# Moving the VectorE evictions between the convolution's taps in the front of an eight-head layer

## What was changed

The table of places is rewritten. The order of the insertions on VectorE stays the same (gate 1, pair 1, product 1, gate 2, pair 2, ... gate 10), and so do all instructions, their number and the programs of the other engines. Most insertions move to an earlier tap: gate 2 from tap 28 of channel tile 0 to tap 19, pair 2 from tap 9 to tap 4 of tile 1, gate 6 from tap 26 to tap 18 of tile 2. Gate 5 goes from tap 3 of tile 2 to tap 27 of tile 1, and gate 7 from tap 3 of tile 3 to tap 26 of tile 2; gate 8 moves from tap 8 of tile 3 to tap 4.

```diff
     CONV_BESIDE = {
-        (0, 4): ("gate", 1), (0, 13): ("in", 1), (0, 17): ("product", 1), (0, 28): ("gate", 2),
-        (1, 9): ("in", 2), (1, 13): ("product", 2), (1, 18): ("gate", 3), (1, 26): ("gate", 4),
-        (2, 3): ("gate", 5), (2, 17): ("in", 3), (2, 21): ("product", 3), (2, 26): ("gate", 6),
-        (3, 3): ("gate", 7), (3, 8): ("gate", 8), (3, 15): ("gate", 9), (3, 23): ("gate", 10)}
+        (0, 4): ("gate", 1), (0, 13): ("in", 1), (0, 17): ("product", 1), (0, 19): ("gate", 2),
+        (1, 4): ("in", 2), (1, 8): ("product", 2), (1, 11): ("gate", 3), (1, 19): ("gate", 4), (1, 27): ("gate", 5),
+        (2, 10): ("in", 3), (2, 14): ("product", 3), (2, 18): ("gate", 6), (2, 26): ("gate", 7),
+        (3, 4): ("gate", 8), (3, 12): ("gate", 9), (3, 20): ("gate", 10)}
```

## What the kernel has to compute

```python
def conformer_conv(u, dw_w, dw_b, ln_g, ln_b, w_proj):
    a, gate = jnp.split(u, 2, axis=-1)
    z = a * jax.nn.sigmoid(gate)
    z = causal_dwconv(z, dw_w) + dw_b
    z = jax.nn.silu(layer_norm(z, ln_g, ln_b))
    return z @ w_proj

def second_block(...):
    h = rms_norm_2(x, norm1_g[l])
    proj = h @ w_in[l]
    (q, k_c, v_c, k_s, v_s, k_w, v_w, g_nsa, u_conv, g_merge) = jnp.split(proj, split_points, axis=-1)
    y_attn = nsa_attention(...) @ w_attn_br[l]
    y_conv = conformer_conv(u_conv, ...)
    g_a, g_b = jnp.split(jax.nn.sigmoid(g_merge), 2, axis=-1)
    x = x + (g_a * y_attn + g_b * y_conv) @ w_out[l]
    ...
```

## Baseline

| | before |
|---|---|
| median of 3 runs | 1952.14 us (1951.98 to 1954.52) |
| the profiled execution, own time | 1951.35 us |
| its span in the trace | 1948.5 us |
| granted TensorE clock, mean | 0.997 of full speed |
| busy share of the span: PE, PEld, DVE, ACT, POOL | 98%, 80%, 49%, 37%, 38% |
| ScalarE rounding of one unit (line 385) | 1060 ns mean |
| GpSimd low part of one unit (line 390) | 2407 ns mean |
| one tap on VectorE (line 1764) | 744 ns mean |

### One profiled run, no edit

The page is one execution under the profiler, slowest core; times in us unless marked ns, Lnnn a source line. Parts: engine busy times, 40 slices in busy tenths (PEclk is TensorE's granted clock), DMA queues, the critical chain, the costliest instruction groups (busy, mean ns, idle before and its releaser), DMA issues.

```text
span 1948.5 us, 22610 instructions
## 1 busy us (share of the span) xinstructions
PE 1919.2 (98%) x9030; PEld 1550.2 (80%) x9030; DVE 951.3 (49%) x1643; ACT 725.9 (37%) x1179; POOL 738.6 (38%) x313
## 2 busy tenths in 40 slices
PE   9999999999999999999999999999999999999998
PEld 7777888888886777888888888777767888888887
DVE  6662554441026555264444005796676765555202
ACT  6553422222244444332222224335664333333221
POOL 2333244444441222414444443343212444444442
PEclk9999999999999999999999999999999999999999
DMA  4522223222231222312223232322111222232222
GB/s 162 171 66 76 65 89 97 97 97 97 98 119 55 88 95 89 101 51 97 98 94 97 95 105 87 119 87 76 44 44 55 98 88 97 98 98 98 97 98 86
DMA packets 52151, 178.59 MB, mean 92 GB/s; under 512 B 5680, under 2 KB 5824, under 8 KB 51792
## 3 DMA queue, kind: packets, MB, share of 16 engines
q1 hardware_dynamic: 45776, 164.09, 25.5%
q10 hardware_dynamic: 6272, 13.07, 2.0%
HBM read 175.00 MB, written 6.33 MB: 93 GB/s over the span
## 4 chain that ended last, share of the span: by engine, by line
PE 87%; DVE 8%; ACT 2%; DMA 1%; issue 1%; POOL 1%; SPq 0%; DVEq 0%; ACTq 0%
PE bank L410 24%; PE bank L412 24%; PE bank L411 24%; DVE bank L1764 3%; PE bank L1394 2%; PE bank L1379 1%; PE bank L1147 1%; PE bank L1141 1%; PE bank L1142 1%; PE bank L1837 1%; PE bank L854 1%; PE bank L909 1%; DVE tmp L1059 1%; PE bank L1357 1%; PE bank L1050 1%
## 5 line engine op out<-in xcount | busy, mean ns | idle before, releaser
L390 POOL TENSOR_TENSOR wlo<-raw,whi 128x1024 fp32r<-128x1024 f32 x284 | 683.4, 2407 | 1168.0 <-ACT whi L385 1167.9
L385 ACT ACTIVATE whi<-raw 128x1024 fp32r<-128x1024 f32 x286 | 303.0, 1060 | 834.7 <-PE bank L412 811.4
L410 PE MATMUL bank<-hh,whi 128*128 128x512 f32 x1384 | 543.4, 393 | 5.5 <-DVE gsig L1720 3.0
L412 PE MATMUL bank<-hh,wlo 128*128 128x512 f32 x1384 | 538.8, 389 | 0.0
L411 PE MATMUL bank<-hl,whi 128*128 128x512 f32 x1384 | 538.7, 389 | 0.0
L410 PEld LDWEIGHTS bank<-hh,whi 128*128 128x128 f32 x1384 | 259.8, 188 | 69.3 <-issue 10.7
L412 PEld LDWEIGHTS bank<-hh,wlo 128*128 128x128 f32 x1384 | 259.8, 188 | 54.4
L411 PEld LDWEIGHTS bank<-hl,whi 128*128 128x128 f32 x1384 | 259.9, 188 | 53.3 <-issue 0.5
L523 DVE TENSOR_TENSOR tmp<-bank,rs 128x512 f32<-128x512 f32 x155 | 106.0, 689 | 241.3 <-PE bank L412 227.1
L410 PE MATMUL bank<-fh,whi 128*128 128x512 f32 x496 | 192.9, 389 | 0.0
L411 PE MATMUL bank<-fl,whi 128*128 128x512 f32 x496 | 192.9, 389 | 0.0
(11 more groups left out here) (282 smaller groups left out, 2413.9 us busy)
## 6 DMA issues: line engine op xcount, KB each, us to landing
raw<-stream SPq DMA_DIRECT2D x307, 512.0 KB, 3.4
bias_scratch<-rel_scratch ACTq DMA_DIRECT2D x1, 4096.0 KB, 18.5
biasB<-bias_scratch ACTq DMA_DIRECT2D x16, 256.0 KB, 2.8
w<-w_in ACTq DMA_DIRECT2D x2, 1024.0 KB, 5.9
out<-y ACTq DMA_DIRECT2D x8, 256.0 KB, 2.1
x<-x_in SPq DMA_DIRECT2D x3, 512.0 KB, 9.2
x<-x_in SPq DMA_DIRECT2D x2, 256.0 KB, 5.6
cst<-consts_in SPq DMA_DIRECT2D x1, 448.0 KB, 4.6
```

The costliest lines, as they stand in the source:

```text
L385: e.activation(slot[u][0][:, :], raw[u % 2][:, :], ACT.Copy).then_inc(*w_hi.done(u))
L390: e.tensor_tensor(slot[u][1][:, :], raw[u % 2][:, :], slot[u][0][:, :].bitcast(F32), ALU.subtract)\
L410: e.matmul(o, wh, h, start=first, stop=False)
L412: return e.matmul(o, wl, h, start=False, stop=last)
```

## Forecast, written ahead of the run

TensorE was taken to bound the stretch at 5.44 us a unit, idling three times; stalls and slow restarts sum to 5.3 us, 1952.1 - 5.3 = 1946.9, with a trifle taken back 1947.0 us, range 1945.6 to 1949.2.

## Timing with the edit

New time over old: 0.9966, so close to no change.

| | before | changed |
|---|---|---|
| median | 1952.14 us (5 runs, 1951.14 to 1954.52) | 1945.87 us (5 runs, 1945.00 to 1947.21) |
| ratio, 95% interval | | 0.9966 (0.9954 to 0.9977) |
| the profiled execution, own time, span | 1951.35 us, 1948.5 us | 1945.43 us, 1943.5 us |
| the stretch, from the transposes after zg 1 to the sums of the convolution | 93.17 us | 88.00 us |
| TensorE's waits in it for an eviction or a low part | 4.3 us, 3 times | none |

The kernel is faster by 0.34%, and the interval is clear of no change. The stretch runs from 1240.77 to 1333.94 us in the trace before and from 1241.74 to 1329.74 us in the trace after. First the page of the changed kernel: the busy shares, the chain of work that ended last, and the group of matmuls that begins every product. The same group in the kernel before stands behind it.

The account below looks back on a forecast made before the run.

Parts of the forecast that it names:

- The sum of the stalls: TensorE's three idle waits in the stretch plus the slow units after them: together 5.3 us, taken off 1952.1 us.
- three stalls of 1.59, 0.45 and 2.85 us: TensorE's waits before gate 3 (1.59 us), gate 5 (0.45 us) and gate 8 (2.85 us), which the new table should remove.
- slow restarts: The units right after the three stalls run 0.12, 0.14 and 0.16 us long; this was counted as gain too.
- a trifle: A small unpriced part of the gain that a later rounding may take back; the forecast was put at 1947.0 us.
- The first stall: Before gate 3, 1.59 us: gate 2's late eviction on VectorE delays its sigmoid, gate 3's weight rounding and GpSimd's low part.
- The walk through the new table: Stepping through the new taps: every eviction comes 1 to 4 us after its unit's end, so VectorE should not wait.
- VectorE's end would stay off the path: Behind the taps VectorE waits 4.75 us for cmp 1, so TensorE's gain should carry on through the following units.
- The other side: An earlier insertion meets an unfinished unit or late sigmoid, holding later evictions back: 1950 us, or 1952; within 0.13, slower 0.02.
- the 2.85 us stall: TensorE's wait before gate 8 for gate 6's late eviction; 8 taps earlier should bring that eviction ahead of the need.

## Looking back

### Why the prediction was right about the stretch and missed outside it

**The main cause.** The change is faster because TensorE, the engine that bounds this stretch, no longer idles in it for VectorE's late evictions. The stretch from the transposes after zg 1 to the sums of the convolution shrank from 93.17 to 88.00 us in the trace, and to 87.99 us in a second trace of the changed kernel: 5.2 us. The medians fell by 6.3 us in the first set of runs and by 5.5 us in a second. With one eviction alone, gate 6's, put back late in the changed table, 5.1 of the 5.2 us were lost again.

**The sum of the stalls.** The prediction added three stalls of 1.59, 0.45 and 2.85 us and the slow restarts of 0.12, 0.14 and 0.16 us behind them, 5.3 us, and expected a trifle of it back. Measured: 5.17 and 5.18 us. (Its subtraction slipped by 0.1 us: 1952.1 - 5.3 is 1946.8 and not 1946.9.) The first stall was read correctly as one that began on VectorE though the trace named GpSimd: with gate 2 evicted 5.9 us sooner against the start of the stretch, the rounding behind its sigmoid waited for TensorE alone.

**The walk through the new table.** It said that each eviction would come 1 to 4 us after its unit, that gates 8 and 9 would be out 0.6 to 1 us before their banks were needed, and that VectorE's end would stay off the path. Measured: 1.2 to 4.7 us after the units; 0.9 and 0.5 us ahead of the banks; VectorE waits 1.64 us for cmp 1 at the end. All of the gain came through to TensorE's next units. Part of that was luck. In the kernel before, VectorE's product of za 3 and zg 3 took 2.20 us beside GpSimd's low part, and in the changed kernel, where GpSimd was idle, 0.69 us. The prediction doesn't mention this. VectorE has no wait between that product and gate 9's eviction, so 1.5 us more there would have been more than the 0.5 us that were left before gate 11: by estimate, a new stall of about 1 us.

**The step that failed: what lies outside the stretch.** The prediction's sum has the stalls of the stretch as its only term. It put the rest of the kernel at nothing without a reason, and its range, 1945.6 to 1949.2 us around 1947.0, left only 1.4 us below. The stretch gave 5.2 us. The medians fell by 6.3 us, to 1945.87 us, and the ratio of the two kernels puts the gain at 6.6 us: 0.9966 x 1952.14 = 1945.5 us, 0.1 us below the range. So 1.1 to 1.5 us lie outside the stretch, and the traces give the table no part in them. The two profiled spans differ by 5.0 us only: 5.2 from the stretch and 0.8 behind it, less 1.0 ahead of it, where at 204 us the granted clock was 1.00 in the trace before and 0.65 in the changed one. Behind it the kernel took 614.56 us before, 613.76 in the changed kernel's first trace and 614.48 in its second; in the first the clock's fall at the very end came later than before, which was worth 1.0 us. The prediction treated the median of three runs before (1951.98 to 1954.52) as exact. In 27 later runs that kernel lay between 1950.23 and 1954.80, and five runs of the changed one gave a median of 1945.87 once and 1947.16 the next time. Which scatter made the first five runs low stays open, since one of them alone was traced.

**The other side was priced wrongly.** The prediction held that, should the 2.85 us stall stay, the kernel would take 1950 us: it treated the stalls as terms that add up. They don't. With gate 6 alone put back late in the changed table the kernel took 1951.1 us and lost 5.1 us of the stretch. With gate 2 alone moved early in the old table it gained 0.1 us of it, and with gate 6 alone 0.8 us. The taps fix when an eviction can happen, and the unit two places later can't start before it. When an earlier stall is taken away, TensorE only reaches the next late eviction sooner and waits there longer. With gate 6 alone moved it waited 2.09 us before gate 9, where there had been no wait. With gate 2 alone moved it waited 3.48 us before gate 5 instead of 0.45; 1.4 us of that came from VectorE, whose product was held up beside GpSimd, and the stall before gate 8 was gone in exchange. The sum of the three stalls held because in the changed table no eviction pins TensorE. No run moved the three late gates alone, so how many of the other moves were needed isn't shown.

**What a late eviction costs beyond the wait.** With gate 2 alone moved, and with gate 6 alone put back, TensorE idled for 3.5 us; behind that the granted clock was 0.50 or 0.51, the lower of its two levels (1.2 GHz), for seven matmuls, and they cost 1.5 us over the pace. After the 2.85 us stall of the kernel before, the clock stayed at 1.00 and the restart cost 0.16 us, and it stayed at 1.00 behind the 2.09 us stall with gate 6 alone moved. One merged stall is therefore dearer than the small ones it replaces: the prediction's price for a stall that stays left this out.

### What to carry to other kernels

Where a busy in-order engine evicts at fixed places of its own program, list for every unit its end, the start of its eviction and the start of the unit that needs the bank. A stall's worth is what TensorE gains until the next eviction that pins it, not its length. Moving one of the late evictions gained 0.1 or 0.8 us here, moving the chain 5.2 us. Look for the smallest slack that is left (here 0.5 us before gate 11), and for what could use it up. And before giving a range, take the spread of executions from parts of the program that the change doesn't touch: here single clock drops at other places were worth 1.0 us each, and the median of five runs moved by 1.3 us.

### What the runs showed of the hardware

VectorE's product of two tiles in SBUF took 0.69 us when GpSimd was idle. Where it started while GpSimd was forming a low part, it took 2.09 us with gate 2 alone moved: it began at 1266.24 and ended at 1268.33, 0.54 us after GpSimd's instruction (1265.39 + 2.40 = 1267.79). With gate 6 alone moved it took 1.61 us, and GpSimd's ended at 1297.62, again 0.54 us before its end; in the kernel before, 2.20 us and 0.55. The three products began 0.75 to 1.33 us into GpSimd's instruction and all ended the same time after it: each waited for its end rather than sharing. The other order shows in the kernel before. There the product of za 2 and zg 2 began 0.12 us ahead of GpSimd's instruction and kept its 0.68 us, and GpSimd's took 2.82 us instead of 2.40. The two pairs of the kernel before, and the pair with gate 6 alone moved:

```profile
1266.33 0.68 DVE L1740 TENSOR_TENSOR zpad<-tmp,tmp 128x512 f32<-128x512 f32 x1
1266.45 2.82 POOL L390 TENSOR_TENSOR wlo<-raw,whi 128x1024 fp32r<-128x1024 f32 x1 [4.62 <-ACT whi L385]
...
1294.25 2.40 POOL L390 TENSOR_TENSOR wlo<-raw,whi 128x1024 fp32r<-128x1024 f32 x1 [3.03 <-ACT whi L385]
1295.00 2.20 DVE L1740 TENSOR_TENSOR zpad<-tmp,tmp 128x512 f32<-128x512 f32 x1
```

```profile
1295.22 2.40 POOL L390 TENSOR_TENSOR wlo<-raw,whi 128x1024 fp32r<-128x1024 f32 x1 [3.05 <-ACT whi L385]
1296.55 1.61 DVE L1740 TENSOR_TENSOR zpad<-tmp,tmp 128x512 f32<-128x512 f32 x1
```

This agrees with the Trainium skill, SBUF — State Buffer, section "Who interferes with whom": a VectorE instruction with two SBUF inputs contends with a GpSimd instruction that reads SBUF, and the one that comes second is blocked until the other has finished.

The taps, with one tile in SBUF and one in PSUM, kept their pace of about 0.67 us beside GpSimd (eight of them took 5.35 us with a low part of 2.40 us among them). In the changed kernel the last product misses GpSimd's instruction, which gave VectorE 1.5 us back. In the kernel before, the blocked product stood five taps ahead of gate 6's eviction, so by an estimate from these 1.5 us about half of the 2.85 us stall before gate 8 was this hold-up.
